# Stick-breaking mixer: the product moved from GpSimd to VectorE, every transposed copy on ScalarE, the output copied first in each step

**Profiler page.** One profiled execution on the slowest core, in us unless ns is written; L12 is line 12 of the kernel. 1 busy time (PEld: TensorE's weight loads), 2 busy tenths in 40 slices (PEclk: granted clock), 3 DMA queues, 4 the chain that ended last, 5 costly groups with the idle time before them and its releaser, 6 DMA issues. The chain is left out here.

```text
span 3662.4 us, 49660 instructions
## 1 busy us (share of the span) xinstructions
PE 3141.4 (86%) x17653; PEld 2633.1 (72%) x17653; DVE 1889.8 (52%) x3748; ACT 1220.2 (33%) x2416; POOL 299.6 (8%) x310
## 2 busy tenths in 40 slices
PE   5886557769779999999987969698867899999998
PEld 4673224446568999999877946586556899999998
DVE  3335979997444444444533146315954444444444
ACT  3234223336332222222213335434633222222223
POOL 0000011114000000000000013004720000000000
PEclk9998678779889999999998979899979999999999
DMA  3110000000321111111113100310032111111111
GB/s 112 45 32 8 0 25 19 19 9 19 98 86 58 36 46 38 54 34 46 34 59 118 49 8 19 115 59 16 15 97 81 57 41 46 34 57 34 46 40 49
DMA packets 188082, 169.98 MB, mean 46 GB/s; under 512 B 26236, under 2 KB 161012, under 8 KB 187956
## 3 DMA queue, kind: packets, MB, share of 16 engines
q1 hardware_dynamic: 187956, 168.40, 15.0%
HBM read 136.21 MB, written 32.16 MB: 46 GB/s over the span
## 5 line engine op out<-in xcount | busy, mean ns | idle before, releaser
L222 PE MATMUL ffn_up<-hT,ffn_uhi 128*128 128x384 f32 (+1 forms) x2112 | 690.1, 327 | 31.1 <-DVE ffn_st L1923 31.1
L224 PE MATMUL ffn_up<-hT,ffn_ulo 128*128 128x384 f32 (+1 forms) x2112 | 689.7, 327 | 0.0
L223 PE MATMUL ffn_up<-hT,ffn_uhi 128*128 128x384 f32 (+1 forms) x2112 | 689.6, 326 | 0.0
L1902 DVE SCALAR_TENSOR_TENSOR ffn_cv<-ffn_G,ffn_ctap,ffn_cv 128x256 f32<-128x256 f32 (+1 forms) x352 | 168.8, 500 | 519.0 <-ACT ffn_cv L1829 514.3
L222 PEld LDWEIGHTS ffn_up<-hT,ffn_uhi 128*128 128x128 f32 x2112 | 397.6, 188 | 32.3 <-issue 31.4
L223 PEld LDWEIGHTS ffn_up<-hT,ffn_uhi 128*128 128x128 f32 x2112 | 397.6, 188 | 0.8
L224 PEld LDWEIGHTS ffn_up<-hT,ffn_ulo 128*128 128x128 f32 x2112 | 397.5, 188 | 0.0
L1937 DVE TENSOR_TENSOR xres<-ffn_dn,xres 128x512 f32<-128x512 f32 (+1 forms) x396 | 263.3, 686 | 153.6 <-PE ffn_dn L224 151.3
L222 PE MATMUL ffn_dn<-ffn_dhi,ffn_ahi 128*128 128x512 f32 x792 | 315.5, 398 | 1.1
L223 PE MATMUL ffn_dn<-ffn_dlo,ffn_ahi 128*128 128x512 f32 x792 | 313.3, 396 | 0.0
L224 PE MATMUL ffn_dn<-ffn_dhi,ffn_alo 128*128 128x512 f32 x792 | 313.3, 396 | 0.0
(11 more groups left out here) (336 smaller groups left out, 5729.0 us busy)
## 6 DMA issues: line engine op xcount, KB each, us to landing
ffn_uraw<-in_w_up_dram SPq DMA_DIRECT2D x88, 512.0 KB, 4.8
ffn_draw<-in_w_down_dram SPq DMA_DIRECT2D x22, 1024.0 KB, 4.9
out_a<-scratch_att SPq DMA_DIRECT2D x16, 512.0 KB, 4.8
proj_even_wraw<-in_w_in_even_dram SPq DMA_DIRECT2D x6, 740.0 KB, 5.2
proj_even_x<-in_x_prompt_dram SPq DMA_DIRECT2D x8, 512.0 KB, 4.5
out_wraw<-in_w_o_even_dram SPq DMA_DIRECT2D x8, 512.0 KB, 4.1
out_x<-in_x_prompt_dram SPq DMA_DIRECT2D x8, 512.0 KB, 3.4
scratch_x<-xres SPq DMA_DIRECT2D x8, 512.0 KB, 2.6
```

The lines of the kernel that those rows point to most:

```text
L222: nc.tensor.matmul(out, lh, rh, start=first, stop=False)
L223: nc.tensor.matmul(out, lh, rl, start=False, stop=False)
L224: return nc.tensor.matmul(out, ll, rh, start=False, stop=last)
L1902: last = v.scalar_tensor_tensor(cv[:, 0, j:j + w], G[:, g0 - 2 + tapno:g0 - 2 + tapno + w], ctap[:, c, tapno:tapno + 1], cv[:, 0, j:j + w] ...
```

**Old kernel.**

| what | us |
|---|---|
| time, median of 3 runs | 3669.27 (3669.24 to 3669.34) |
| profiled execution | 3664.22, span 3662.4 |
| busy in the whole span: PE, DVE, ACT, POOL | 3141.4, 1889.8, 1220.2, 299.6 |
| scans on DVE (L1196, 72 of them, first start 2511.3, last 2672.1) | 127.6, mean 1784 ns |
| products on POOL (L956, 72 of them, last start 2674.4) | 131.6, mean 1848 ns |
| PE waiting with the value products (L1053) for DVE's output copy (L1203) | 25.8 |

**Task.**

```python
z = einsum('bqhd,bshd->bhqs', q, k) * HEAD_DIM ** -0.5
mask = k_pos[None, :] < q_pos[:, None]
log_beta = log_sigmoid(z)
log_1m = where(mask, log_sigmoid(-z), 0.0)
after = cumsum(log_1m, axis=3, reverse=True) - log_1m
a = where(mask, exp(log_beta + after), 0.0)
out = einsum('bhqs,bshd->bqhd', a, v)
```

**Patch.** POOL keeps four memsets and then returns; its product is done by DVE (`weigh`), for both heads after both heads' scans. Head 1's transposed blocks are copied by ACT too. In each step DVE first copies the output of unit i-2, then scans and weighs unit i+3.

```diff
-        if mla:
+        if mla or stick:
             return "act"
         return "act" if x == 0 else "dve"
...
                         g.memset(left[s][h][:, SEQ:SEQ + 1], 1.0).then_inc(cleared, 1)
-                pool.wait_ge(cleared, FROM + 4)
+                return
...
-                    if stick:
-                        pool.wait_ge(scan_done[h], FROM + i + 1)
-                        pool.wait_ge(taken_done[h], FROM + chunks_until(i))
-                        g.tensor_tensor(pr, pr, left[i % 2][h][0:n, SEQ - w + 1:SEQ + 1], ALU.mult).then_inc(prob_ready[h], 1)
...
+            def weigh(i, h):
+                p, t = ALL[i]
+                n, w = queries(t), key_tile(t)[0]
+                if i == 0:
+                    dve.wait_ge(cleared, FROM + 4)
+                dve.wait_ge(scan_done[h], FROM + i + 1)
+                dve.wait_ge(taken_done[h], FROM + chunks_until(i))
+                pr = prob[i % ring][h][0:n, 0:w]
+                v_.tensor_tensor(pr, pr, left[i % 2][h][0:n, SEQ - w + 1:SEQ + 1], ALU.mult).then_inc(prob_ready[h], 1)
...
                 for i in range(ahead):
-                    scan(i, 0)
-                    if i + 1 < ahead:
-                        scan(i, 1)
+                    for h in range(2):
+                        scan(i, h)
+                    for h in range(2):
+                        weigh(i, h)
                 for i in range(n_units):
-                    pieces_of(dve, "dve", i, "t", 0)
-                    if i + ahead - 1 < n_units:
-                        scan(i + ahead - 1, 1)
-                    pieces_of(dve, "dve", i, "t", 1)
+                    if i >= 2:
+                        output(i - 2)
                     if i + ahead < n_units:
-                        scan(i + ahead, 0)
-                    if i:
-                        output(i - 1)
-                output(n_units - 1)
+                        for h in range(2):
+                            scan(i + ahead, h)
+                        for h in range(2):
+                            weigh(i + ahead, h)
+                for i in (n_units - 2, n_units - 1):
+                    output(i)
```

More of the change, by code:

```diff
@@ L952, in _ @@
                     pr = prob[i % ring][h][0:n, 0:w]
-                    if stick:
-                        pool.wait_ge(scan_done[h], FROM + i + 1)
-                        pool.wait_ge(taken_done[h], FROM + chunks_until(i))
-                        g.tensor_tensor(pr, pr, left[i % 2][h][0:n, SEQ - w + 1:SEQ + 1], ALU.mult).then_inc(prob_ready[h], 1)
[L957 to L960, removed]
+                    c = 2 * (i % ring) + h
+                    pool.wait_ge(rcp_done[h], FROM + i + 1)
+                    g.tensor_scalar(pr, pr, rr[0:n, c:c + 1], 1.0, ALU.mult, ALU.mult).then_inc(prob_ready[h], 1)
         @block.tensor
```

**Estimate beforehand.** The prediction took the mixer to be bound by three engines taking turns, not by sums (up to 15 us gain): about 44.5 us per pair against nearly 42, about 9 us more over three to four pairs, so 3678 us, between 3657 and 3690.

**Outcome.** Change in run time: +0.3%.

The changed kernel takes 3679.66 us (median of 8 runs, 3678.41 to 3682.98) against 3669.26 us for the kernel before (8 runs beside them, 3665.94 to 3669.55). The ratio is 1.003 with a 95% interval of 1.002 to 1.0041: 10.4 us slower.

What follows compares the result with a forecast made beforehand.

Steps and rivals of the forecast that it cites:

- DVE's sums: In the mixer, scans fall from 127.6 to about 92 us, the product adds about 47; DVE's sum falls from about 165 to 148.
- ACT's sum: In the mixer, ACT's sum of work rises from about 121 to 149 us, with head 1's copies about 28 us.
- The size of the loss: Mixer: about 38 + 6.5 = 44.5 us per pair of heads against nearly 42, three to four pairs, about 9 us more.
- The step that missed: Behind the widest units, PE's products wait for DVE's late output copy; the round costs 3.5 to 4.2 us a step.
- The other side: PE and ACT run ahead during the wide units, sums decide, 3657 us; faster by over 0.2% had chance 0.22.

**Why the prediction was right, and where it was not.**

**The main cause.** The change makes the kernel 10.4 us slower (3669.26 to 3679.66 us) because the copy that frees PE's output bank now stands behind both scans and both products of a unit in DVE's queue. With that copy alone moved ahead of the scans, and every instruction left on its engine, the kernel took 3662.88 us, 16.8 us less and 0.15% under the kernel before. The kernel before with all transposed copies on ACT took 3666.42 us (ratio 0.9998); with the output copy then placed behind both scans instead of between them it took 3679.48 us (ratio 1.0029).

**The forecast of DVE's sums was right.** The prediction put the scans without POOL at 92 us (89.5 measured), the product on DVE at 47 us (48.3) and DVE's sum at 148 us (147.8, down from 164.4; the gain that this would bring by itself is 17 us by the prediction's numbers, where it says up to 15). It said that this saving would not shorten the kernel, and it did not. DVE's load is not what sets the time: with the output copy moved ahead of the scans DVE's sum is 147.4 us, as in the changed kernel, and the kernel takes 16.8 us less; with head 1's copies taken off DVE in the kernel before, its sum fell from 164.4 to 145.6 us and the time changed by a ratio of 0.9998.

**ACT's sum was put too high.** The copies of head 1 were to add 28 us to ACT. ACT's copies in the mixer rose from 27.0 to 45.7 us, 18.7 us, since copies in a row overlap: two of 512 columns took 1.08 us together (at 2600.63 us), one alone 0.60 us. This did not matter: with head 1's copies cut to an eighth ACT's copies fell to 32.3 us, and the kernel took 3678.20 us.

**The size of the loss was right, partly by luck.** The prediction took 38 us of work and 6.5 us of idle time on DVE per pair of heads, 44.5 us in all. The period, from one unit of 128 columns to the next, measured 44.5 us (43.4 us for the next pair), against 41.7 us before, but it came with 35.4 us of work and 9.1 us of idle time; these two errors cancel. The work was too high from the start, since 148 us in four pairs are 37 us each. Of the idle time 7.0 us lie in the narrow stretch behind the widest units, where 6 to 7 us were forecast, and 2.0 us ahead of the scans of 512 and 640 columns. The mixer became 9.4 us longer, where about 9 us was forecast for three to four pairs; taken from one pair's products of 768 columns to the next one's (for the first pair, from the first scan), each of the four pairs lost 2.1 to 2.8 us.

**The step that missed is where the wait lies.** The prediction said that behind the widest units PE's value products wait for the late output copy, and that the round from there through transposes, scores and sigmoids costs 3.5 to 4.2 us a step. PE does not wait there, and none of its steps grew: the products of 768, 896, 1024 and 320 columns start 4.2, 3.1 and 3.6 us apart before (2588.44, 2592.65, 2595.75, 2599.30 us) and after (2598.47, 2602.69, 2605.79, 2609.34 us), and PE is busy for the whole of these 10.9 us in both kernels. DVE does idle there, as forecast, with 4.4 to 4.6 us from output copy to output copy (2595.43, 2600.05, 2604.49, 2609.01 us) and 1.5 to 3 us of work a step. But it waits for a PE that never stops (2.46, 1.93 and 1.59 us ahead of its scans, and 0.75 and 0.28 us ahead of its output copies).

PE waits for the copy in the wide stretch ahead, where DVE scans the units of 512 to 1024 columns: 0.6 to 3.3 us a step and 9.9 us per pair, against 6.2 us before. There the whole loss of the period arises. From the products of 320 columns to those of 768 PE took 33.6 us instead of 30.9, 2.8 us more, and the period grew by 2.8 us. PE has room in the wide stretch and could have worked ahead; in the narrow one it has none, so what it lost can't be made up. The pair of kernels that differ in the place of the copy alone shows the same: 30.8 us for the wide stretch with the copy between the two scans, 33.9 us with it behind both, and 10.9 us for the narrow one in each. With the copy ahead of both scans and products PE waits 3.4 us in a period, the unit of 128 columns is scanned without a wait, and the period is 41.0 us.

**The other side was there.** The strongest way to a faster kernel, that PE and ACT run ahead during the wide units and the sums decide, was put at 3657 us. It needs the earlier output copy, and even then only 3662.88 us are reached, since DVE still idles 6.1 us in a period.

**What to carry to other kernels.**

When work moves to an engine that also frees another engine's buffer, look at where the freeing instruction stands in that engine's queue, not at the engine's sum of work: here one place in the order was worth about 11 us, while 19 us less work on DVE, with head 1's copies moved to ACT, was worth nothing. Units that change in width need the engines to run ahead in one stretch to pay for the next, so a wait in a stretch where the waiting engine has room to spare can still set the time: here PE's longer waits in the wide units cost 2.8 us a pair that the fully busy narrow units could not give back. "First in the step" tells nothing of lateness by itself; compare the two instruction orders and see behind which work of which unit an instruction stands.

**What the runs showed of the hardware.**

POOL's products slow DVE's scans by a lot: a scan of 1024 columns took 2273 ns with POOL idle, 3308 ns in the kernel before and 3601 ns with the product back on POOL; all 72 scans took 89.5, 127.6 and 131.3 us. The Trainium skill ("SBUF — State Buffer", section "Who interferes with whom") says that a DVE instruction with two SBUF inputs contends with a GpSimd instruction that reads SBUF. Both of the scan's inputs are `rest` in SBUF, and the traces agree: without POOL's products the scans are 38 us shorter in all. That the shared reading is the reason, no run here shows.

The scan costs twice the product per column: from 512 to 1024 columns it rises from 1212 to 2273 ns (2.07 ns per column), the product from 676 to 1209 ns (1.04 ns). For the product the Trainium skill ("VectorE: DVE Perf Modes", section "The TRN2 errata — SBUF-src ops pay a fixed extra latency per instruction") gives (N+151)/0.96 ns for a float32 add, by which an estimate for the product is 1224 and 691 ns; the trace's means are 15 ns shorter.

PE's clock fell behind its longest wait. Behind the 3.26 us ahead of 2593.34 us the granted clock fell to 0.50, the lower of its two levels (1.2 GHz), and eight transposes took 1.97 us, against 1.09 us a step later. The kernel before shows 0.50 too behind its 3.06 us wait (ahead of 2582.25 us), and the mean granted clock of both periods is 0.96, so the clock explains little of the difference. Two stretches of the kernel after, with the granted clock third from the end:

```profile
2594.00:2596.00 2.00, 2.00 (x18) 1.67 (x15) 1.71 (x5) 0.00 (x0) 0.00 (x0) 0.50 0.11 33
...
2600.00:2602.00 2.00, 2.00 (x18) 1.50 (x18) 0.29 (x1) 1.23 (x3) 0.00 (x0) 1.00 0.11 33
```
